# The last stage, the second input projection and attention's end rewritten with fused norms

**Profiler page.** How to read it: one execution, slowest core, us unless ns; L and a number is a source line. 1 busy time by engine, 2 the same in 40 slices (tenths; PEclk the granted TensorE clock), 3 DMA queues, 4 the chain that set the end, 5 groups by cost and what they waited for, 6 DMA issues and landing times. The chain is left out here.

```text
span 2697.1 us, 39484 instructions
## 1 busy us (share of the span) xinstructions
PE 2331.0 (86%) x15320; PEld 1642.8 (61%) x15320; DVE 863.8 (32%) x2138; ACT 430.6 (16%) x1058; POOL 500.2 (19%) x629
## 2 busy tenths in 40 slices
PE   4999879998299999999949987999389999999950
PEld 3999745654266666666629984556266666666630
DVE  1322435564610111101127665565711011111008
ACT  1010122221011111111101113222001111111112
POOL 0000013444011111111110011344011111111117
PEclk8999979998599999999979998999589999999985
DMA  9454430001397999999841113000289999999943
GB/s 356 147 185 153 155 109 11 22 22 41 136 369 294 392 400 389 387 399 394 327 160 65 47 41 130 20 24 16 83 349 391 391 384 395 386 386 381 371 190 128
DMA packets 130505, 608.65 MB, mean 226 GB/s; under 512 B 20608, under 2 KB 23680, under 8 KB 111984
## 3 DMA queue, kind: packets, MB, share of 16 engines
q1 hardware_dynamic: 112400, 569.61, 54.5%
q0 software_dynamic: 16864, 37.78, 3.7%
q10 hardware_dynamic: 1152, 0.03, 0.0%
HBM read 599.41 MB, written 42.04 MB: 238 GB/s over the span
## 5 line engine op out<-in xcount | busy, mean ns | idle before, releaser
L1874 PEld LDWEIGHTS gate_up<-room,w_gate_up 128*128 128x128 f32 x4608 | 521.1, 193 | 31.5 <-issue 31.5
L1874 PE MATMUL gate_up<-room,w_gate_up 128*128 128x128 f32 x4608 | 528.0, 277 | 3.1 <-DVE room L1781 3.1
L1883 PE MATMUL down<-w_down,room 128*128 128x512 f32 x576 | 256.8, 599 | 0.0
L1891 PE MATMUL gate_up_short<-w_gate_up,room 128*64 128x512 f32 x1152 | 255.1, 595 | 0.0
L1790 DVE TENSOR_TENSOR room<-room,gate_up 128x128 f32<-128x128 f32 x144 | 41.4, 288 | 597.8 <-ACT room L1809 597.8
L1891 PEld LDWEIGHTS gate_up_short<-w_gate_up,room 128*64 128x64 f32 x1152 | 79.5, 137 | 171.2 <-issue 171.2
L1883 PEld LDWEIGHTS down<-w_down,room 128*128 128x128 f32 x576 | 106.5, 190 | 123.0 <-issue 120.5
L1793 DVE TENSOR_TENSOR room<-room,gate_up_short 128x256 f32<-128x256 f32 x36 | 15.2, 421 | 495.1 <-ACT room L1815 495.1
L1501 POOL COPY rows_idx<-slot_token 128x1 int32 (+1 forms) x78 | 14.3, 183 | 789.9 <-PE rows_turned L1861 709.2
L1904 PE MATMUL down<-w_down,room 128*64 128x512 f32 x576 | 131.5, 598 | 11.9 <-ACT room L1817 11.9
L1325 PE MATMUL proj<-w_out,mixT 128*128 128x512 f32 x288 | 129.5, 592 | 0.0
(11 more groups left out here) (352 smaller groups left out, 3211.7 us busy)
## 6 DMA issues: line engine op xcount, KB each, us to landing
w_gate_up<-in_w_exp_gate SPq DMA_DIRECT2D x72, 2048.0 KB, 9.1
w_gate_up<-in_w_exp_up SPq DMA_DIRECT2D x72, 2048.0 KB, 13.8
w_down<-in_w_exp_down SPq DMA_DIRECT2D x72, 2048.0 KB
ada_w<-in_w_ada SPq DMA_DIRECT2D x48, 1024.0 KB, 7.0
h_rows<-h SPq DMA_DIRECT2D x18, 512.0 KB, 2.6
w_out<-in_w_out SPq DMA_DIRECT2D x2, 4096.0 KB, 13.9
w_in<-in_w_in SPq DMA_DIRECT2D x2, 3072.0 KB, 17.2
xn<-expert_rows SPq DMA_DIRECT2D x10, 512.0 KB, 4.0
```

The costliest lines, as they stand in the source:

```text
L1874: mm = nc.tensor.matmul(H[j % 2][:, o, :], wgu[0][:, o, k, j * P:(j + 1) * P], xT[0][:, k, :], start=k == 0, stop=k == KT - 1)
L1883: mm = nc.tensor.matmul(Y[:, h, :], hid[:, j, :], wd[0][:, j, h * 512:(h + 1) * 512], start=j == 0, stop=j == JT - 1)
L1891: mm = nc.tensor.matmul(Hs[c * HP:(c + 1) * HP, :, :], xT[1][:, k, :], wgu[1][:, :, k, c * 2 * P:(c + 1) * 2 * P], start=k == 0, stop=k == ...
```

**Timings so far.**

| what | value |
|---|---|
| median of 3 runs | 2699.07 us |
| the profiled execution's own time | 2698.96 us |
| its span | 2697.1 us |
| mean granted TensorE clock | 0.927 of full |
| PE / DVE / ACT / POOL busy | 86% / 32% / 16% / 19% of the span |
| second input projection, first fetch issued and last tile turned | 1386.18 and 1604.4 us |
| last stage, first fetch issued to the end of the span | 2613.12 to 2697.1 us |
| second input projection, TensorE turns tile 1 and tile 2 | 1432.75 and 1454.83 us |
| logits of the last tile copied, layer 0 and layer 1 | 684.03 and 1915.78 us |

**Computes.**

```python
def layer_norm(t, gain=None, bias=None):
    mu = t.mean(-1, keepdims=True)
    var = jnp.square(t - mu).mean(-1, keepdims=True)
    y = (t - mu) * lax.rsqrt(var + LN_EPS)
    return y if gain is None else y * gain + bias

def modulate(t, shift, scale):
    return layer_norm(t) * (1 + scale) + shift

for layer in range(DEPTH):          # x is 1024 x 1024, ctx 256 x 1024
    h = modulate(x, sh1, sc1)       # hc from ctx likewise
    y, yc = parallel_mixers(h, hc, ...)      # h @ w_in, mixers, concat @ w_out
    x = layer_norm(RES_ALPHA * x + g1 * y, ln1_g[layer], ln1_b[layer])
    h2 = modulate(x, sh2, sc2)
    f = hier_moe(h2, w_router_group, w_router_expert, ...)   # top-2 rows, gated and summed
    x = layer_norm(RES_ALPHA * x + g2 * f, ln2_g[layer], ln2_b[layer])
    # ctx goes the same way in layer 0; in layer 1 it gives keys and values alone
return x
```

**Modification.** In `finish`, all expert rows get buffers of their own and are fetched ahead of the stores; ScalarE makes two diagonal matrices of gates for each tile, and TensorE forms the gated sum in PSUM with them. A norm with gain and bias becomes two fused VectorE operations, (y - mean) * gain and then * rstd + bias; in `finish` the second is split between ScalarE (* rstd) and GpSimd (+ bias) for all tiles but the last. `g2` is fetched behind the first tile, and the gain and bias behind the second. In `project_again` the loop is written out, `combine` takes the fused form, its first gating goes to ScalarE, and the second tile is fetched after the vectors. In `attend`, the last norm 1 and the last two norms 2 take the fused form on VectorE, the router of tile N-3 comes after the last projection instead of before it, `add_one(1)` is issued earlier on GpSimd, the last step's `heads` go before the copies of the turned tile, and ScalarE takes over three of the last four such copies. Semaphore declarations are left out below, and of `finish` only the new text is shown.

```diff
 def combine(nc, v, s, g, t, ya, yb, g2, lng, lnb, r, used, dst):
 
-    x = g.x[:, bass.ds(t, 1), :].rearrange("p a d -> p (a d)")
-    gate = g.gate[:, bass.ds(t, 1), :].rearrange("p a d -> p (a d)")
-    nc.vector.tensor_scalar(ya, ya, gate[:, 0:1], None, ALU.mult).then_inc(s.sem, s.up())
-    v.wait_ge(s.sem, s.at())
-    nc.vector.scalar_tensor_tensor(ya, yb, gate[:, 1:2], ya, ALU.mult, ALU.add).then_inc(used, 1)
+    x = g.x[:, t, :]
+    nc.vector.scalar_tensor_tensor(ya, yb, g.gate[:, t, 1:2], ya, ALU.mult, ALU.add).then_inc(used, 1)
     v.wait_ge(used, t + 1)
     nc.vector.tensor_tensor(ya, ya, g2, ALU.mult).then_inc(s.sem, s.up())
     v.wait_ge(s.sem, s.at())
     nc.vector.scalar_tensor_tensor(ya, x, ALPHA, ya, ALU.mult, ALU.add).then_inc(s.sem, s.up())
     v.wait_ge(s.sem, s.at())
-    rows_norm(nc, v, s, ya, ya, r, t).then_inc(s.sem, s.up())
+    rows_stats(nc, v, s, ya, r)
+    v.wait_ge(r.var_ready, t + 1)
+    nc.vector.scalar_tensor_tensor(ya, ya, r.mv[:, 0:1], lng, ALU.subtract, ALU.mult).then_inc(s.sem, s.up())
     v.wait_ge(s.sem, s.at())
-    nc.vector.tensor_tensor(ya, ya, lng, ALU.mult).then_inc(s.sem, s.up())
-    v.wait_ge(s.sem, s.at())
-    return nc.vector.tensor_tensor(dst if dst is not None else x, ya, lnb, ALU.add)
+    v.wait_ge(r.rstd_ready, t + 1)
+    return nc.vector.scalar_tensor_tensor(dst if dst is not None else x, ya, r.rstd[:, :], lnb, ALU.mult, ALU.add)
...
-        def tiles(eng, body, steps=None, per=0):
-
-            with loop(nc, eng, 0, LOOP) as i:
-                if steps:
-                    steps.enter(i, per)
-                for q in range(2):
-                    body(i * 2 + q, q)
-            if steps:
-                steps.leave(LOOP)
-            for t in range(2 * LOOP, NT):
+        gated, used = sem("y_gated"), sem("y_used")
+        kv_only = lambda t: t >= LT
+        stream = lambda t: 1 if t >= LT else 0
+
+        def tiles(body):
+
+            for t in range(NT):
                 body(t, t % 2)
...
                 fetch(0, 0)
-                fetch(1, 1)
                 g2_of = lambda s: g.mods[l - 1, s:s + 1, 5 * D:6 * D].to_broadcast([P, D])
                 sp.dma_start(g2[:, 0, :], g2_of(0)).then_inc(vec_ld, 16)
                 for j, n in enumerate(("ln2_g", "ln2_b")):
                     sp.dma_start(ln2[:, j, :], a[n][l - 1:l, :].to_broadcast([P, D])).then_inc(vec_ld, 16)
+                fetch(1, 1)
                 sp.wait_ge(landed[0], 32)
...
-                    v.wait_ge(landed[q], (t - q) * 16 + 32)
+                    v.wait_ge(gated, t + 1)
...
+                def gating(t, q):
+                    act.wait_ge(landed[q], (t - q) * 16 + 32)
+                    nc.scalar.activation(xn[q][:, :], xn[q][:, :], ACT.Copy, scale=g.gate[:, t, 0:1]).then_inc(gated, 1)
...
+                    if t + 2 < NT:
+                        gating(t + 2, q)
...
@@ attend
-                    if u == LT:
-                        add_one(1)
...
                     if rtr(t):
                         norm_power(nc, pool, g, n2, t - 2)
-                        if t - 2 < N - 1:
+                        if t - 2 < N - 2:
                             modulate_rows(t - 2)
                     if att(t):
                         diagonals(t)
+                    if t == N - 1 and N > LT:
+                        add_one(1)
                     if prj(t):
...
-                    v.wait_ge(n1.rstd_ready, u + 1)
-                    nc.vector.tensor_scalar(x, x, n1.mv[:, 0:1], n1.rstd[:, :], ALU.subtract, ALU.mult).then_inc(norm1_done, 1)
-                    if u == N - 1:
-                        v.wait_ge(norm1_done, N)
-                        nc.vector.tensor_tensor(x, x, ln1[:, 0, :], ALU.mult).then_inc(gained, 1)
+                    if u < N - 1:
+                        v.wait_ge(n1.rstd_ready, u + 1)
+                        nc.vector.tensor_scalar(x, x, n1.mv[:, 0:1], n1.rstd[:, :], ALU.subtract, ALU.mult).then_inc(norm1_done, 1)
+                    else:
+                        v.wait_ge(n1.var_ready, N)
+                        v.wait_ge(ln1_in, 32)
+                        nc.vector.scalar_tensor_tensor(x, x, n1.mv[:, 0:1], ln1[:, 0, :], ALU.subtract, ALU.mult).then_inc(gained, 1)
                         v.wait_ge(gained, N)
-                        nc.vector.tensor_tensor(x, x, ln1[:, 1, :], ALU.add).then_inc(x_ready, 1)
+                        v.wait_ge(n1.rstd_ready, N)
+                        nc.vector.scalar_tensor_tensor(x, x, n1.rstd[:, :], ln1[:, 1, :], ALU.mult, ALU.add).then_inc(x_ready, 1)
 
                 def norm2(u):
                     h = hb[u % 2][:, :]
                     v.wait_ge(x_ready, u + 1)
-                    rows_norm(nc, v, s, g.x[:, u, :], h, n2, u).then_inc(norm2_done, 1)
-                    if u == N - 1:
-                        v.wait_ge(norm2_done, N)
-                        nc.vector.tensor_tensor(h, h, vec[:, 2, :], ALU.mult).then_inc(scaled2, 1)
-                        v.wait_ge(scaled2, N)
-                        nc.vector.tensor_tensor(h, h, vec[:, 1, :], ALU.add).then_inc(h2_ready, 1)
+                    x = g.x[:, u, :]
+                    if u < N - 2:
+                        rows_norm(nc, v, s, x, h, n2, u).then_inc(norm2_done, 1)
+                    else:
+                        rows_stats(nc, v, s, x, n2)
+                        v.wait_ge(n2.var_ready, u + 1)
+                        v.wait_ge(one_added, 2 if is_ctx(u) else 1)
+                        nc.vector.scalar_tensor_tensor(h, x, n2.mv[:, 0:1], vec[:, 2, :], ALU.subtract, ALU.mult).then_inc(scaled2, 1)
+                        v.wait_ge(scaled2, u + 1)
+                        v.wait_ge(n2.rstd_ready, u + 1)
+                        nc.vector.scalar_tensor_tensor(h, h, n2.rstd[:, :], vec[:, 1, :], ALU.mult, ALU.add).then_inc(h2_ready, 1)
 
                 def h2_turned(u):
-                    for half in range(2):
+                    for half in range(2 if u < N - 2 else 1):
...
+                    if t == N - 1:
+                        heads(t)
+                    if rtr(t) and t != N:
                         h2_turned(t - 2)
-                    if att(t):
+                    if t < N - 1:
                         heads(t)
 
...
+                    if t >= N:
+                        for half in range(2) if t == N else (1,):
+                            b, n = turn_of["h2", t - 2, half, 0]
+                            act.wait_ge(T_full[b], n + 1)
+                            nc.scalar.activation(hT[:, 4 * half:4 * half + 4, :], T[b][:, :, :], ACT.Copy).then_inc(T_read[b], 1)
...
                         project_half(t - 1, 1)
+                    if t == N:
+                        router(N - 3)
...
-                    if rtr(t):
+                    if rtr(t) and t != N - 1:
                         router(t - 2)
...
@@ finish
...
+        ya, yb = sb("ya", [P, LT, D]), sb("yb", [P, LT, D])
         g2, ln2 = sb("g2", [P, D]), sb("ln2", [P, 2, D])
+        diag = sb("gate_diag", [P, LT, 2, P])
+        mv, rstd = sb("mean_var", [P, LT, 2]), sb("deviation", [P, LT])
+        stats, spare = sb("norm_stats", [P, 2, 6]), sb("norm_spare", [P, 1])
+        S = [psum(f"gated_sum{i}", [P, 2, 512]) for i in range(2)]
         with nc.Block() as block:
             @block.sync
             def _(sp):
+                def fetch(t):
+                    fetch_experts(sp, g, t, ya[:, t, :], yb[:, t, :], landed[t])
+
+                fetch(0)
+                sp.dma_start(g2[:, :], g.mods[l, 0:1, 5 * D:6 * D].to_broadcast([P, D])).then_inc(g2_in, 16)
+                fetch(1)
                 for j, n in enumerate(("ln2_g", "ln2_b")):
+                    sp.dma_start(ln2[:, j, :], g.a[n][l:l + 1, :].to_broadcast([P, D])).then_inc(ln_in, 16)
+                for t in range(2, LT):
+                    fetch(t)
                 for t in range(LT):
                     sp.wait_ge(x_ready, t + 1)
                     sp.dma_start(g.out[0, t * P:(t + 1) * P, :], g.x[:, t, :]).then_inc(stored, 16)
                 sp.wait_ge(stored, 16 * LT)
             @block.gpsimd
             def _(pool):
+                pool.wait_ge(ln_in, 32)
+
+                def deviation(t):
+                    pool.wait_ge(var_ready, t + 1)
+                    nc.gpsimd.tensor_tensor(rstd[:, t:t + 1], mv[:, t, 1:2], g.k[:, K_EPS:K_EPS + 1], ALU.add).then_inc(eps_added, 1)
+                    pool.wait_ge(eps_added, t + 1)
+                    nc.gpsimd.tensor_tensor(rstd[:, t:t + 1], rstd[:, t:t + 1], g.k[:, K_NH:K_NH + 1], ALU.pow).then_inc(rstd_ready, 1)
+
+                deviation(0)
+                for t in range(LT - 1):
+                    deviation(t + 1)
+                    pool.wait_ge(normed, t + 1)
+                    nc.gpsimd.tensor_tensor(g.x[:, t, :], ya[:, t, :], ln2[:, 1, :], ALU.add).then_inc(x_ready, 1)
             @block.scalar
             def _(act):
+                for t in range(LT):
```

(128 more changed lines are left out.)

36 lines of the change are left out of this document (6 added, 30 removed).

**Forecast.** The prediction took three stretches as each bounded by something else, among them VectorE with GpSimd in the last stage and TensorE in the second projection; 18, 13 and 6 us sum to 37 us less: 2662 us, between 2651 and 2673.

**Outcome.** Run time went down by 1.2%.

The changed kernel takes 2669.24 us, the median of four runs (2661.04 to 2670.38), against 2699.37 us (2698.83 to 2700.94) in the same comparison: a ratio of 0.9883, with a 95% interval of 0.9865 to 0.9901. That is 30 us less. The profiled execution took 2669.63 us, and its span is 2667.7 us, against 2697.1 us before.

The account below looks back on a forecast made before the run.

Parts of the forecast that it names:

- The last stage: Last stage, bound by a chain through VectorE and GpSimd: earlier start, shorter tiles and shorter end, together 18 us less.
- The tiles: Last stage: each tile takes 6.2 us instead of 7.16 us, 1 us less over seven steps, 7 us.
- The start: Last stage: with g2 behind the first tile, VectorE starts near 2623 us instead of 2631.75 us, 8.5 us.
- The end behind the last multiplication by g2: Last stage: the fused last norm drops a wait and two passes but still waits for GpSimd's addition of tile 6, 2.5 us.
- Attention's ends: End of attention in both layers: fused last norms and the moved router, together 13 us less.
- The fused norms: Attention's end: two fused passes replace three and hide the wait, 2 us for each of two norms in both layers, 8 us.
- The router ahead of the last projection: Attention's end: moving the router of tile N-3 saves 1.98 us in layer 1, about 4 us in layer 0, 5.5 us.
- The second projection: Second input projection, bound by TensorE at 22 us a tile: gains at first and last tile, almost none between, together 6 us.
- the landing of the vectors: Second projection, first tile: 1 MB less ahead of the bias it waited for until 1400.13 us gives 3 us.
- the gating on ScalarE: Second projection, first tile: gating on ScalarE (0.75 us) and the shorter norm give 2.5 us.
- From the turn of tile 1 to the turn of the last: Second projection: almost nothing gained in the middle; the last tile gives 0.5 us.
- The rival in the prediction: Last-stage additions and fused passes block each other, 8.5 us a tile; projection instruction loading, 3 us a tile: 2706 us; slower 0.01.

**Why the prediction was right in its range and its direction, and 7 us too low in its middle.**

The kernel got faster, 2669.24 us against a forecast of 2662 us between 2651 and 2673 us. The main cause of the gain is that three places on the path that sets the end got shorter independently of each other. Each put alone into the kernel before gave its part: the new last stage 12.9 us (2686.05 us), the new attention ends 12.9 us (2685.97 us), the new second projection 7.3 us by the medians and about 4 us by the ratio (2691.67 us). They add up to 33.1 us by the medians and 30.8 us by the ratios, and together they gave 30.1 us by the medians and 31.6 us by the ratio. The middle was too low because the last stage and the fused norms gave less than forecast and untouched stages took longer; that attention's ends as a whole came near their forecast is in part luck, since errors both ways met there.

**The last stage: 18 us forecast, 13.7 us measured in the traces.** The mechanisms were right, and the sizes of the tiles and of the start were off.

- The tiles were the term most mis-sized. The prediction gave each of seven steps 6.2 us instead of 7.16 us, because GpSimd's addition holds VectorE up where they meet: 7 us. They gave 3.4 us: the multiplications by g2 of the first and the last tile lie 44.25 us apart instead of 47.65 us. The larger error was in the reading of the kernel before. Its pace of 7.16 us held in the later steps alone; the first two took 5.23 and 6.53 us, so that its seven steps were 2.5 us shorter than seven times 7.16 us. Its rows behind the first multiplication at 2631.75:

```profile
2636.98 1.24 DVE L1988 TENSOR_TENSOR ya_end<-ya_end,g_end 128x1024 f32<-128x1024 f32 x1
...
2643.51 1.23 DVE L1988 TENSOR_TENSOR ya_end<-ya_end,g_end 128x1024 f32<-128x1024 f32 x1
...
2650.67 1.22 DVE L1988 TENSOR_TENSOR ya_end<-ya_end,g_end 128x1024 f32<-128x1024 f32 x1
```

The smaller error was in the new tile: two steps of 5.3 us and five of 6.73 us make 44.25 us, against seven times 6.2 us, 43.4 us. GpSimd's addition of 2.35 us comes just when VectorE is to add the residual, which then takes 2.65 us instead of 1.22 us. With those additions left out a tile took 5.31 us, the last stage 59.3 us instead of 70.3 us, and the kernel 2657.91 us. So 11 us of the last stage lie between what VectorE needs and what it gets: 7.1 us in the tiles and 3.8 us at the end, where the last operation also waits for the addition of tile 6. The Trainium skill, "SBUF — State Buffer", section "SBUF: two separate sides", says of the port pair that VectorE and GpSimd share that whichever starts first gets the pair "for the whole instruction", and counts among VectorE's users of it the operations with two SBUF inputs. The trace agrees: the multiplication that has one operand in PSUM kept its 1.21 us beside a running addition, and the one with both in SBUF did not.
- The start was forecast 8.5 us earlier and is 7.1 us earlier, 11.5 us after the first fetch. The sum of tile 0 on TensorE runs from 2602.64 to 2608.80 us, 6.2 us, because TensorE had idled 16.9 us: the granted clock is 0.50 until 2607.7 us, and matmuls take 2.05, 1.91 and 1.76 us that take 1.02 us once it is 1.00. Fetching the vectors late again cost 3.3 us of the start. Of the other 3.9 us, 2.8 us come of waiting for g2 alone: in the kernel before g2 had landed 15.8 us after the first fetch, and the bias, for which VectorE waited, only at 18.6 us. The last 1.1 us is how much sooner g2 landed with the vectors fetched late again. Over all traces the start is 17.2 to 18.6 us with the old last stage and 10.7 to 12.8 us with the new one and its early fetch.
- The end behind the last multiplication by g2 takes 14.5 us instead of 17.7 us; 2.5 us were forecast and 3.2 us came.

**Attention's ends: 13 us forecast, 15.9 us measured.** The forecast's two terms, 8 and 5.5 us, make 13.5 us. The first was too large, the second too small, and a third was not there.

- The fused norms were forecast at 8 us, 2 us for each of two norms in both layers. They gave about 1.1 us each, 4.5 us in all. In layer 1 the last norm 1 takes 3.15 us behind its statistics instead of 4.27 us, and the norm 2 behind it 3.14 us instead of 4.26 us. The prediction had the wait of 0.93 us hidden, and 0.52 us of it stay; the two fused passes take 1.31 and 1.28 us in place of three of 0.81, 1.23 and 1.23 us.
- The copies of the turned tile had no term. Before, two of them stood on VectorE between the two norms; the change gives them to ScalarE, and that is 1.1 us in each layer. The timeline in layer 1 before:

```profile
1902.30 1.28 DVE L1182 COPY h2T<-turn 128x512 f32<-128x512 f32 x2
1903.50 0.69 DVE L204 BATCH_NORM_STATS2 norm_stats<-x_res 128x6 f32<-128x512 f32 x1
```

and after:

```profile
1884.55 1.08 ACT L1254 ACTIVATE h2T<-turn 128x512 f32<-128x512 f32 x2 [0.27 <-PE turn L1289]
...
1887.96 0.69 DVE L204 BATCH_NORM_STATS2 norm_stats<-x_res 128x6 f32<-128x512 f32 x1
```

Norms and copies together take VectorE's last half, from its first operation to the last logits, from 20.1 us to 16.65 us in both layers.
- The router ahead of the last projection was forecast at 5.5 us, and 9.1 us are left. Layer 1 gave 2.0 us, which is the router's own time. Layer 0 gave 7.1 us: 4.9 us because the projection now follows the last values at once, where a wait of 1.87 us and a router of 3.15 us stood between them, and 2.1 us because the projection itself is faster from its start to VectorE's first operation on its second half, 14.0 us instead of 16.2 us. With the new attention ends alone in the kernel before, these two steps gave the same 7.0 us, and 1.8 us were lost ahead of them.

The parts are told apart by the traces; neither the fused norms nor the copies were run without the move, nor was the new order of `heads` and `add_one` run alone. With the router put back, and all else kept, the kernel took 2680.25 us, 11 us more, of which its trace has 7.3 us in layer 0's attention and 5.5 us in layer 1's. What the prediction priced was the router and its wait; what it left out was the clock behind it. In layer 0 TensorE had waited 1.87 us for VectorE's copies, and ran most of the router and then the first matmuls of the projection at 1.2 GHz. The same 4 us by windows (length, busy time of each engine, then the granted clock as a share of 2.4 GHz), before:

```profile
core 0: us, PE busy (x) PEld busy (x) DVE busy (x) ACT busy (x) POOL busy (x), PEclk, DMA share, GB/s
...
646.00:650.00 4.00, 4.00 (x13) 2.91 (x13) 1.49 (x5) 0.20 (x1) 2.35 (x1) 0.50 0.01 4
```

and after:

```profile
core 0: us, PE busy (x) PEld busy (x) DVE busy (x) ACT busy (x) POOL busy (x), PEclk, DMA share, GB/s
...
646.00:650.00 4.00, 4.00 (x20) 1.97 (x17) 2.34 (x4) 0.38 (x1) 3.00 (x3) 1.00 0.00 0
```

Before, the first two matmuls of that projection (four records in the trace) took 3.76 us, after 1.98 us. With the router put back the granted clock was again 0.52 from 646 to 650 us and 0.50 from 650 to 653 us, behind a wait of 2.29 us. The Trainium skill, "TensorE: Matmul & The Clock Gate", section "What's actually happening", has the clock gated by how busy the engine has been of late, between 1.2 and 2.4 GHz. The rows agree: 0.50 behind the wait and the small router matmuls, 1.00 where the projection follows the last values at once.

**The second projection: 6 us forecast, 4.3 us measured.** TensorE bounds it, as forecast: 22.08 us from one turn to the next before and after, so the shorter VectorE chain shows only at the two ends. Of the start 5.5 us were forecast; tile 0 is turned 3.4 us earlier in the trace of the changed kernel, of which 1.5 us are the landing of the vectors (3 us forecast), 0.8 us the gating on ScalarE and 1.1 us the fused norm. That trace is the least favourable of five. In the three traces with the old projection tile 0 is turned 26.2 to 27.8 us after the first fetch, in the five with the new one 21.7 to 24.4 us, and 22.4 us with the projection changed alone, where the whole stretch gained 6.9 us. So the forecast of 5.5 us for the start was about right, and what the changed kernel's trace lacks is mostly that its vectors landed late: VectorE began 12.4 us after the first fetch, in the other four 9.7 to 10.5 us. From the turn of tile 1 to the turn of the last it is 0.6 us less, where 0.5 us were forecast.

**What no term had: 4.5 us lost in untouched stages.** The first softmax of layer 0 came at 386.0 us instead of 382.4 us, and the last experts took 1.1 us more. In the six other programs, whichever stages they had changed, that softmax came between 382.9 and 384.5 us, so the traces of the kernels before and after lie at the two ends of a spread of some microseconds. In the kernel after, VectorE got to a step of the pooling 0.9 us later, TensorE idled 6.1 us instead of 5.4 us, and the granted clock was 0.61 from 354 to 358 us instead of 1.00. What starts the spread stays open.

The rival in the prediction, that the additions and longer passes would block each other for 8.5 us a tile and that the written-out loop would load instructions for 3 us a tile, named a blocking that is there, at 1.4 us a tile and a pace of 6.73 us, and a cost per tile that no trace shows: a tile of the projection still takes 22.08 us.

**What to carry to other kernels.**

When two engines block each other, price the coincidence and not only the work: look which operation of the steady tile the other engine's long one falls on, and whether that one reads one of its inputs from PSUM. A pace read from two tiles in the middle is not the pace of all: read the distance from the first tile to the last, too. When a chain gets shorter in several ways at once, look for small operations of another job that stand in it; here two copies were worth as much as a fused norm. Small work for an idle moment does not belong in front of the last large work of a stage if it must wait for another engine; it costs its own time, its wait, and the clock of what follows. Where TensorE bounds a stage, a lighter chain on VectorE is worth only what it shortens before the first tile and after the last.

**What the runs showed of the hardware that was not expected.**

In two of the five traces with the written-out projection TensorE stopped for 4.87 us in the middle of one accumulation, though the profile shows nothing that it waited for. The timeline of the kernel whose last stage leaves GpSimd's large additions out:

```profile
1404.30 1.22 PE L679 MATMUL bankA<-hT,w_in 128*128 128x128 f32 x4 [1.59 <-ACT hT L639]
1410.39 1.86 PE L679 MATMUL bankA<-hT,w_in 128*128 128x128 f32 x7 [4.87 <-issue]
```

In the kernel with the router put back the same gap of 4.87 us follows the same four records, and ends at 1415.15 us. In the changed kernel, with the projection changed alone and with the vectors late it is not there, and the stretch from the fetch to the first softmax of layer 1 is 276.9 to 279.5 us instead of 281.1 and 283.5 us. The written-out loop is not needed for it: with the last stage alone changed, and the old loop, TensorE idled 3.65 us ahead of the same accumulation instead of 1.6 us. All of these kernels were then filling the weights from HBM: from 1395 to 1410 us the transfers of the kernel without the additions moved 350 to 420 GB/s. In both traces with the 4.87 us the stop ends as the transfers do: 395 GB/s from 1408 to 1410 us and 37 GB/s from 1411 us in the one, 410 GB/s until 1415 us and 148 GB/s behind it in the other. In the other three TensorE works on beside the same transfers. What it waited for, its instructions perhaps, was not tried and stays open.

GpSimd's power on one column, which makes the deviation, takes 0.55 us when VectorE is free and 1.40 us beside a fused operation, whose two large inputs both lie in SBUF. So a fused norm hides the wait for the deviation only in part: 0.52 us of the 0.93 us stay.
